# The last two output units of three feed-forwards: only the last is multiplied by token groups

### What is the reference?

```python
def _swiglu(h, w_in, w_out):
    g, u = jnp.split(h @ w_in, 2, axis=-1)
    return (jax.nn.silu(g) * u) @ w_out

def _rmsnorm(x, g):
    xf = x.astype(jnp.float32)
    y = xf * lax.rsqrt(jnp.mean(xf * xf, axis=-1, keepdims=True) + NORM_EPS)
    return (y * g.astype(jnp.float32)).astype(x.dtype)

def _prenorm(h, gain, shift, scale):
    return _rmsnorm(h, gain) * (1.0 + scale) + shift
```

### What was edited?

At the three boundaries behind a feed-forward, unit 6 is multiplied on all 512 columns, as units 0 to 5 are, and only unit 7 by groups of 256. `half_sum` of group 0 then stands after the first half of unit 7's second group, and `half_spread` after its end. The two splits of the next product's first unit move from around the root and the reciprocal to the place after unit 6 is evacuated, ahead of unit 7's group 0 on VectorE and ScalarE. One add, one square and one sum of squares on 256 columns go, and unit 6 has them on 512 columns. The boundary "ffn2" stays as it was. The set `half_units`, which chooses where a split unit lies in its buffer, loses its first unit.

```diff
--- before.py
+++ after.py
@@ -869,8 +869,7 @@
                     opening()
                 elif stage == "norm":
                     if args[7] in HALVED:
-                        half_units.update({"odd": range(c.units - 2, c.units + 3), "ffn2": range(c.units - 1, c.units + 2)}
-                                          .get(args[7], range(c.units - 2, c.units + 2)))
+                        half_units.update(range(c.units - 1, c.units + (3 if args[7] == "odd" else 2)))
                     c.add(norm_hi=DC * args[1])
                 elif stage == "merge":
                     c.add(norm_hi=DC)
@@ -1093,11 +1092,12 @@
             def tail_of(name, unit):
 
                 added = c.of["blocks"] + DC + CREDIT
-                c.add(blocks=DC + 2)
+                pieces = 2 if name == "ffn2" else 1
+                c.add(blocks=DC + pieces)
                 unit(added)
                 if name in MOD_AT_NORM:
                     norm_rows(name, 0, ROWS_FIRST[name])
-                second = lambda: half_sum(1, added + 2)
+                second = lambda: half_sum(1, added + pieces)
                 rows = lambda: name in MOD_AT_NORM and norm_rows(name, ROWS_FIRST[name], MOD_AT_NORM[name][2])
                 return second, rows
 
@@ -1123,11 +1123,10 @@
                         m.then_inc(S("half_mm"), 1)
 
                 def unit(added):
-                    part(0, 0)
+                    pe_blocks(pe, c, 0, 0, half, 2 * T, hid_h, hid_l, 1, P)
                     part(1, 0)
-                    part(0, 1)
-                    half_sum(0, added)
-                    part(1, 1, lambda: half_spread(0))
+                    part(1, 1, lambda: half_sum(0, added))
+                    half_spread(0)
                     c.units += 2
                 return tail_of(name, unit)
 
@@ -2166,26 +2165,26 @@
                 for b in range(per_unit):
                     square(src, i * (2 * per_unit) + (s * per_unit + b), s if per_unit == 1 else b, n)
 
-            def square_half(before, j, p):
-
-                blk = DC - 2 + 2 * p + j
+            def square_half(before, j, p, pieces):
+
+                blk = DC - pieces + pieces * p + j - (2 - pieces)
                 act.wait_ge(S("sq_added"), before + blk + 1)
                 sl = slice(p * T, (p + 1) * T)
                 nc.scalar.activation(sq2[:, j:j + 1, sl], hT[:, DC - 2 + j:DC - 1 + j, sl], ACT.Square)\
                     .then_inc(S("sq_ready"), 1)
 
-            def tail_squares(wait_second):
+            def tail_squares(wait_second, pieces):
 
                 before, halves_before = c.of["blocks"], c.of["halves"]
                 def square_part(j, p):
                     if p == 0:
-                        act.wait_ge(S("half_added"), halves_before + j + 1)
+                        act.wait_ge(S("half_added"), halves_before + j - (2 - pieces) + 1)
                     else:
                         wait_second(j)
-                    square_half(before, j, p)
-                for j in range(2):
+                    square_half(before, j, p, pieces)
+                for j in range(2 - pieces, 2):
                     square_part(j, 0)
-                c.add(halves=2)
+                c.add(halves=pieces)
                 return square_part
 
             def sqrt_table():
@@ -2213,11 +2212,11 @@
 
             def norm_by_halves(shift, name, square_part):
 
-                act_split(act, 0, 0, c.units, (0,))
+                if name == "ffn2":
+                    act_split(act, 0, 0, c.units, (0,))
                 root_of_half(0)
-                act_split(act, 0, 0, c.units, (1,))
-                if name != "ffn2":
-                    square_part(0, 1)
+                if name == "ffn2":
+                    act_split(act, 0, 0, c.units, (1,))
                 e0 = c.of["norm_prod"]
                 c.add(norm=1, norm_prod=2 * DC)
                 def highs(p, lo, hi):
@@ -2365,9 +2364,12 @@
                         act_split(act, 0, 1, c.units + 1)
                         act.wait_ge(S("evac_done"), u0 + DC - 2 + CREDIT)
                         square(dst, DC - 3, 1, n_tok)
-                        square_part = tail_squares(lambda j: act.wait_ge(S("evac_done"), u0 + DC - 1 + j + CREDIT))
+                        act_split(act, 0, 0, c.units + 2)
+                        act.wait_ge(S("evac_done"), u0 + DC - 1 + CREDIT)
+                        square(dst, DC - 2, 0, n_tok)
+                        square_part = tail_squares(lambda j: act.wait_ge(S("evac_done"), u0 + DC + CREDIT), 1)
                         c.units += 2
-                        c.add(blocks=DC + 2)
+                        c.add(blocks=DC + 1)
                         return square_part
                     pairs_of(act, c, 4, square_former, ahead=act_split, final=final and n == 1, first=n == 1)
                     if n == 1:
@@ -2770,7 +2772,7 @@
                     for b in range(2):
                         square(hT, 4 + b, b, args[1])
                     done = c.units + 2 + CREDIT
-                    square_part = tail_squares(lambda j: act.wait_ge(S("evac_done"), done))
+                    square_part = tail_squares(lambda j: act.wait_ge(S("evac_done"), done), 2)
                     c.units += 2
                     c.add(blocks=DC + 2)
                 elif stage == "out":
@@ -2829,12 +2831,12 @@
                     for b in range(per_unit):
                         sq_add(i * (2 * per_unit) + ((s - 1) * per_unit + b), (1 - s) if per_unit == 1 else b, n)
 
-            def tail_of(gate0, sums_at, second_ready, done):
+            def tail_of(gate0, sums_at, second_ready, done, pieces):
 
                 before, halves_before = c.of["blocks"], c.of["halves"]
                 def add(j, p):
                     if p == 0:
-                        dve.wait_ge(S("half_mm"), halves_before + j + 1)
+                        dve.wait_ge(S("half_mm"), halves_before + j - (2 - pieces) + 1)
                     else:
                         second_ready(j)
                     k, sl = DC - 2 + j, slice(p * T, (p + 1) * T)
@@ -2846,11 +2848,11 @@
                     elif done(j):
                         ins.then_inc(S("evac_done"), 1)
                 def squares(j, p):
-                    blk, sl = before + DC - 2 + 2 * p + j, slice(p * T, (p + 1) * T)
+                    blk, sl = before + DC - pieces + pieces * p + j - (2 - pieces), slice(p * T, (p + 1) * T)
                     dve.wait_ge(S("sq_ready"), blk + 1)
                     dve.wait_ge(S("sq_added"), blk + CREDIT)
                     nc.vector.tensor_tensor(ss[:, sl], ss[:, sl], sq2[:, j, sl], ALU.add).then_inc(S("sq_added"), 1)
-                c.add(halves=2)
+                c.add(halves=pieces)
                 return add, squares
 
             def sq_close(per_unit, n):
@@ -3066,12 +3068,13 @@
                     if name == "ffn2":
                         add(0, 1)
                     add(1, 1)
-                    squares(0, 1)
-                dve_split(dve, 0, 0, c.units, (0,))
-                if name != "ffn2":
-                    add(0, 1)
+                    if name == "ffn2":
+                        squares(0, 1)
+                if name == "ffn2":
+                    dve_split(dve, 0, 0, c.units, (0,))
                 reciprocal(0)
-                dve_split(dve, 0, 0, c.units, (1,))
+                if name == "ffn2":
+                    dve_split(dve, 0, 0, c.units, (1,))
                 pieces(0, {2: add_second, 4: lambda: squares(1, 1)})
                 if name == "odd":
                     return lambda: reciprocal(1), lambda: pieces(1)
@@ -3186,17 +3189,19 @@
                         pairs_of(dve, c, 3, down, ahead=dve_split, first=True, unroll=True)
                         dve_split(dve, 0, 1, c.units + 1)
                         u = c.units
-                        add, squares = tail_of(8 * N_MOD * gate[0] + 24 * gate[1] + 16, lambda j, p: ps[:, 2 * j + p, 0:T],
+                        add_part, squares = tail_of(8 * N_MOD * gate[0] + 24 * gate[1] + 16, lambda j, p: ps[:, 2 * j + p, 0:T],
                                                lambda j: dve.wait_ge(S("mm_done"), halves(0, u + j, 1) + HALF_CREDIT),
-                                               lambda j: True)
-                        add(0, 0)
-                        sq_add(DC - 3, 1, n_tok)
-                        add(1, 0)
-                        squares(0, 0)
+                                               lambda j: True, 1)
+                        c.units -= 6
+                        down(3, 0)
+                        c.units += 6
+                        dve_split(dve, 0, 0, c.units + 2)
+                        sq_add(DC - 2, 0, n_tok)
+                        add_part(1, 0)
                         squares(1, 0)
                         c.units += 2
-                        c.add(blocks=DC + 2)
-                        return add, squares
+                        c.add(blocks=DC + 1)
```

(3 more changed lines are left out.)

### What did one profiled run look like?

How to read it: one execution, slowest core, us unless ns; L and a number is a source line. 1 busy time by engine, 2 the same in 40 slices (tenths; PEclk the granted TensorE clock), 3 DMA queues, 4 the chain that set the end, 5 groups by cost and what they waited for, 6 DMA issues and landing times.

```text
span 2943.1 us, 51728 instructions
## 1 busy us (share of the span) xinstructions
PE 2896.1 (98%) x19962; PEld 2580.6 (88%) x19962; DVE 1973.7 (67%) x3133; ACT 1313.9 (45%) x1964; POOL 0.2 (0%) x4
## 2 busy tenths in 40 slices
PE   9999999999999999999999999999999999999999
PEld 6888898888788887888879999999899999998998
DVE  5856763657747677464766668677776786787666
ACT  4432333433222333223345656555655565556555
POOL 0000000000000000000000000000000000000000
PEclk9999999999999999999999999999999999999999
DMA  8636642036446355453324655455456645554564
GB/s 248 200 110 177 190 143 81 30 101 186 144 143 192 95 161 163 139 147 91 115 72 117 189 171 168 142 161 168 142 157 191 188 131 165 162 164 137 164 194 135
DMA packets 610352, 439.50 MB, mean 149 GB/s; under 512 B 22173, under 2 KB 569849, under 8 KB 610041
## 3 DMA queue, kind: packets, MB, share of 16 engines
q1 hardware_dynamic: 609172, 436.70, 50.2%
q10 hardware_dynamic: 996, 0.23, 0.0%
HBM read 430.84 MB, written 1.05 MB: 147 GB/s over the span
## 4 chain that ended last, share of the span: by engine, by line
PE 90%; DVE 7%; ACT 1%; issue 1%; DMA 0%; SPq 0%; ACTq 0%; DVEq 0%
PE ps L489 28%; PE ps L491 27%; PE ps L490 27%; DVE wlo L438 2%; ACT whi L431 1%; PE ps L2008 1%; PE ps L2020 1%; PE ps L1988 1%; PE ps L911 1%; PE ps L1016 1%; PE ps L1466 0%; PE ps L1217 0%; PE ps L580 0%; DMA raw<-ffn_w_in 0%; PE ps L1919 0%
## 5 line engine op out<-in xcount | busy, mean ns | idle before, releaser
L489 PE MATMUL ps<-xh,whi 128*128 128x256 f32 (+1 forms) x3856 | 1226.7, 318 | 19.4 <-DVE xl L3100 4.2
L491 PE MATMUL ps<-xh,wlo 128*128 128x256 f32 (+1 forms) x3856 | 1204.2, 312 | 0.0
L490 PE MATMUL ps<-xl,whi 128*128 128x256 f32 (+1 forms) x3856 | 1204.2, 312 | 0.0
L438 DVE TENSOR_TENSOR wlo<-raw,whi 128x1024 fp32r<-128x1024 f32 x732 | 868.2, 1220 | 161.6 <-ACT whi L431 159.3
L431 ACT ACTIVATE whi<-raw 128x1024 fp32r<-128x1024 f32 x731 | 747.3, 1053 | 430.5 <-PE ps L491 371.0
L489 PEld LDWEIGHTS ps<-xh,whi 128*128 128x128 f32 x3856 | 726.4, 188 | 97.8 <-issue 40.1
L491 PEld LDWEIGHTS ps<-xh,wlo 128*128 128x128 f32 x3856 | 727.6, 189 | 46.4
L490 PEld LDWEIGHTS ps<-xl,whi 128*128 128x128 f32 x3856 | 726.9, 189 | 44.2
L489 PE MATMUL ps<-hid_h,whi 128*128 128x256 f32 (+1 forms) x1116 | 365.2, 327 | 0.0
L491 PE MATMUL ps<-hid_h,wlo 128*128 128x256 f32 (+1 forms) x1116 | 363.2, 325 | 0.0
L490 PE MATMUL ps<-hid_l,whi 128*128 128x256 f32 (+1 forms) x1116 | 363.0, 325 | 0.0
(11 more groups left out here) (406 smaller groups left out, 2667.1 us busy)
## 6 DMA issues: line engine op xcount, KB each, us to landing
raw<-ffn_w_in SPq DMA_DIRECT2D x176, 512.0 KB, 6.0
mod_pair<-ada_w SPq DMA_DIRECT2D x56, 1024.0 KB, 5.3
raw<-w_in SPq DMA_DIRECT2D x96, 512.0 KB, 4.5
raw<-w_ffn_in SPq DMA_DIRECT2D x88, 512.0 KB, 4.8
raw<-w_gate SPq DMA_DIRECT2D x64, 512.0 KB, 3.9
raw<-ffn_w_out SPq DMA_DIRECT2D x64, 384.0 KB, 3.7
raw<-ffn_w_out SPq DMA_DIRECT2D x64, 320.0 KB, 3.6
mod_w<-ada_w SPq DMA_DIRECT2D x16, 1024.0 KB, 10.0
```

Of the source, the lines that this page charges most:

```text
L438: nc.vector.tensor_tensor(split_at(unit, wlo, s, h), raw[:, s, h, :], split_at(unit, whi, s, h).bitcast(F32), ALU.subtract).then_inc(S("lo ...
L489: nc.tensor.matmul(dst, w_h, x_h, start=start, stop=False)
L490: nc.tensor.matmul(dst, w_h, x_l, start=False, stop=False)
L491: return nc.tensor.matmul(dst, w_l, x_h, start=False, stop=stop)
```

### How long did it take before?

| what | value |
|---|---|
| time, median of three | 2943.99 us |
| profiled execution: its time / its span | 2944.92 us / 2943.1 us |
| TensorE busy | 2896.1 us, 98% of the span |
| VectorE busy | 1973.7 us, 67% |
| ScalarE busy | 1313.9 us, 45% |
| granted TensorE clock, mean | 0.997 |
| chain that ended last | TensorE 90%, VectorE 7%, ScalarE 1%, issue 1% |
| TensorE's waits for `xl` of the norm by groups (line 3052) | 1.8 us in 6 waits |

### What was expected?

The prediction took TensorE to bound the kernel at these boundaries. Its terms summed to +0.8 us at "mix" and +2 us each at "ffn1" and "odd", about 5 us, giving 2948 us, range 2941 to 2955.

### Faster or slower?

The edit hardly moved the run time (+0.16%).

After the change the kernel takes 2949.01 us (median of 20 runs, 2944.05 to 2954.28), against 2944.24 us for the kernel before in runs beside it (20 runs, 2936.30 to 2950.13). The ratio is 1.0016 with an interval of [1.0009, 1.0023]: 2.6 to 6.8 us slower, 4.7 in the middle. The forecast was 2948 us.

The account below looks back on a forecast made before the run.

Parts of the forecast that it names:

- The gain from longer matmuls is small: At each changed boundary, thirty matmuls on 512 columns instead of sixty on 256 save about 0.2 us.
- TensorE waits about 1 us ahead of the sum of group 0: Before group 0's sum, VectorE and ScalarE need some 6.2 us after unit 6; TensorE has only 5.3 us of work.
- Nothing is left to run behind the spread: Between group 0's spread and the next product's first matmul, TensorE idles about 1.9 us where it idled 0.3.
- At "mix" modulation matmuls fill this gap: Behind the spread at "mix", 2.8 us of modulation matmuls give TensorE work; this boundary costs +0.8 us.
- Half a microsecond comes back: In the normed pieces, the sum of squares no longer interrupts, which returns half a microsecond.
- Some 2 us each at "ffn1" and "odd": Net cost at these two boundaries, +2 us each; with +0.8 at "mix", about 5 us or 0.16% in all.
- The danger that the forecast named: At the next product's first units: the late norm starves them too, 3.5 us per boundary, 2955 us; slower had chance 0.11.
- The first rival: Ahead of group 0's sum: unit 6's evacuation and two splits are the cost; posed for the experiments, no chance given.
- The second: Behind TensorE's long wait: the clock fallen to half is the cost; posed after the profile, no chance given.

### Why was the prediction right?

The main cause, stated outright: the change puts the spread of group 0's norm behind the last matmul of the boundary, so the spread comes 2.2 us later after unit 5 than before (14.78 us instead of 12.61 at "ffn1"; with the two moved splits put back where they were, 14.11), and VectorE's work behind it, which sets when the next product can run, comes later by that less about half a microsecond. The boundaries "mix", "ffn1" and "odd" then cost 0.67, 1.66 and 1.55 us, read as the added distance from unit 5's evacuation to the spread of group 1's norm: 3.9 us of the measured 4.7 (interval 2.6 to 6.8). With only the spread put behind unit 7's second group, in the kernel before, the boundary "ffn1" cost 1.69 us; with it put nine matmuls earlier, in the kernel after, 0.73.

- **The gain from longer matmuls is small.** Right. Unit 6 on 512 columns took 6.80 us, from unit 5's evacuation to its own (1391.52 to 1398.32 at "odd"), 0.227 us a matmul; sixty matmuls on 256 columns at 0.118 us are 7.07. The saving is 0.27 us per boundary, forecast 0.2.
- **TensorE waits about 1 us ahead of the sum of group 0, because VectorE first evacuates unit 6 and makes two splits.** The mechanism is right, the size too large: 0.44 us. The forecast put the work of VectorE and ScalarE from unit 6's end to the sum at 6.2 us, where the terms that it names (0.88, 2.35 and 2.7) give 5.9; it took 5.65 (1398.32 to 1403.97). Rows that follow each other at once start sooner than the last one's duration ends: the evacuation lasts 0.88 us and the next sum starts 0.79 us after it, a sum of 0.68 us is followed after 0.60.
- **Nothing is left to run behind the spread, so TensorE idles about 1.9 us ahead of the next product, where it idled 0.3.** Right: 1.84 us at "odd" and 1.85 at "ffn1", from 0.18 before.
- **At "mix" modulation matmuls fill this gap, and the wait ahead of the sum is what it costs.** Half right. There is no wait behind the spread, 2.8 us of other matmuls lie in it, and the forecast of 0.8 us came out as 0.67. But the late spread alone, with no work moved ahead of the sum and no wait there, cost 0.57 at "mix". Its price, too, follows VectorE: the split that comes next starts 1.73 us later with the change, 1.62 with the late spread alone and 1.09 with the splits put back, and the prices of 0.67, 0.57 and 0.02 are about 1.06 us less each time, since before the change the split was done that much earlier than TensorE needed it. With the spread nine matmuls earlier the split is 0.75 us later, inside this slack, and 0.38 is left, for which VectorE does not account; there TensorE itself starts on the next product 0.57 us later.
- **Half a microsecond comes back, because a sum of squares no longer interrupts the normed pieces.** Right in size. The spread is 2.17 us later at "ffn1" and the price 1.66. The sum of squares of 0.42 us is gone from VectorE's chain behind the spread; in the kernel before with a late spread, where it is still there, 1.78 us of delay cost 1.69.
- **Some 2 us each at "ffn1" and "odd", about 5 us in all.** 1.66 and 1.55, and 3.9 in all; the wait ahead of the sum was the oversized term. The runs, with 2.6 to 6.8 us, cannot tell 3.9 from 5, so that 2949.01 us came within about 1 us of the forecast 2948 is in part luck.

What the forecast did not see is that VectorE, and not TensorE's idle time, passes the delay on. At "ffn1" the next product's second unit started about 0.15 us after VectorE's split of it ended, before and after the change, and with the wait filled by other matmuls, so that the first unit started 0.9 us later still, the boundary cost 1.80 us, hardly more. In all six changed kernels the price of "ffn1" is within 0.1 us of how much later this split starts: 1.66 for 1.68 us with the change, 1.69 for 1.61 with the late spread alone, 0.73 for 0.73 with the spread nine matmuls earlier, 1.05 for 1.06 with the splits put back, and with the wait filled 1.80 for 1.72 in the kernel after and 1.59 for 1.60 in the kernel before with the late spread. The end of a wait on TensorE is a symptom here; the late spread acts through VectorE, which is busy nearly without a gap from the spread to that split (busy for 7.09 of the 7.40 us between the first normed piece and the split, at "ffn1" after the change). The size came out near all the same: TensorE's added idle time at "ffn1" (0.45 and 1.85 us, less the 0.18 before and the 0.27 saved) is 1.85 us, close to the 1.68 that VectorE passes on. The danger that the forecast named, that the late norm starves the next product's first units as well, at 3.5 us a boundary, did not come: no boundary cost more than 1.66 us after the change.

The first rival, the splits moved ahead of the sum, explains a smaller part at "ffn1": with them put back the prices were 0.02 ("mix"), 1.05 ("ffn1") and 1.72 ("odd", where TensorE's clock fell in that kernel). The second, the clock that fell to half behind the long wait, is not the cost in the kernel after: with the clock kept at 1.00 by matmuls that nothing reads "ffn1" still cost 1.80 us. What lies between 3.9 and the measured 4.7 us isn't settled; the interval covers it, and the rest of the program scatters by several microseconds from run to run (in a later set of runs the same kernel after took 2943.59 us).

### What carries over to other kernels?

When an engine runs through a boundary without a gap, look for what each block of its work hides before merging blocks: here the 0.27 us saved by longer matmuls cost 1.8 us of cover for a chain through three engines. Price a small change by a distance between two events of the same boundary, both outside the change: here it repeated to 0.02 us at "mix" where whole runs scatter by ten, though a fallen clock moved it by half a microsecond at "odd", so look at the clock of each execution. And ask which engine paces the stretch behind the wait, since in the kernel after filling the wait gave nothing.

### What did the runs show of the hardware?

Behind a wait of TensorE of 1.84 to 1.91 us the granted clock fell from 1.00 to 0.50 (1.2 instead of 2.4 GHz) for about 3 us of matmuls in five of six cases: at "ffn1" after the change, and at "ffn1" and "odd" both in the kernel before with only the spread put late and in the kernel after with the splits put back. At "odd" after the change it stayed at 1.00. It did not fall at "ffn1" and "odd" with the spread nine matmuls earlier, where the wait was about 0.8 us, nor with the wait filled. The wait alone is not shown to be what lowers the clock: in the kernel before it also fell to 0.50 for about 3 us near 1824 and 2401 us, where the trace lists no wait of TensorE in the 11 us ahead.

At "ffn1" the fallen clock cost nothing that shows, since VectorE sets the pace there (1.66 us with it after the change, 1.80 with the wait filled). At "odd" it cost 0.55 us with the late spread (2.15 to 1.60 when the wait was filled, one execution each). The two kernels whose clock fell at "odd" cost 0.54 and 0.66 us more there than VectorE's split was late (2.15 for 1.61 and 1.72 for 1.06); the four others cost up to 0.10 us less.

The Trainium skill, "TensorE: Matmul & The Clock Gate", Part 1, gives the gate two states, 1.2 and 2.4 GHz; the windows agree, with 0.50 and 1.00.
